# First GLU tile of a hybrid decoder layer: three chunks summed together, and another order of ScalarE's and VectorE's work around it

### What does this kernel compute?

```python
hn = rmsnorm(h, norm_mix_g)                 # rows of 1024
z = hn @ w_in + b_in                        # w_in is 1024 x 2048
za, zg, zu, zv = split(z, [512, 1024, 1536])
a = za * jax.nn.sigmoid(zg)                 # GLU, 512 channels
a = causal_depthwise_conv(a, conv_w, conv_b)
```

### What was edited?

In the first tile the gate and value sums of three chunks (six banks) are advanced together over the first six q; two banks for the transposes of blocks 4 and 5 are taken ahead of them. After those transposes each of the six sums gets its last two q and is closed, one bank after another. Blocks 6 and 7 are transposed after the fourth chunk, as before. ScalarE does the squares and the `finish` of blocks 6 and 7 ahead of the first tile's four sigmoids, and VectorE scales these blocks ahead of the first tile's products.

```diff
@@ -533,7 +533,10 @@
         i.then_inc(b.full, 1)
 
     def transposes(ring, key, src):
-        b, n = ring.take(*key)
+        transposes_in(ring.take(*key), src)
+
+    def transposes_in(taken, src):
+        b, n = taken
         if n:
             pe.wait_ge(b.out, n)
         pv = b.b16()
@@ -559,24 +562,30 @@
 
     def glu_first():
 
-        four = []
-        for c in range(2):
+        early = [k.r1.take("A1", 4 + s) for s in range(2)]
+        six = []
+        for c in range(3):
             for nm, c0 in (("g", 512), ("a", 0)):
                 b, n = k.r1.take("glu", 0, nm, c)
                 if n:
                     pe.wait_ge(b.out, n)
-                four.append((b, c0 + c * 128))
+                six.append((b, c0 + c * 128))
         for q in range(8):
             if q == 6:
 
-                A1(1, 0)
-                A1(1, 1)
+                for s in range(2):
+                    pe.wait_ge(k.hs.sem, k.hs.count(0, 4 + s))
+                    transposes_in(early[s], rows(rows1(k, 4 + s)))
             if q % 2 == 0:
                 pe.wait_ge(k.ld_win["q%d" % (q // 2)], 16)
-            for b, c0 in four:
-                i = pe.matmul(b.f32(), lhsT=k.w_glu[:, q, c0:c0 + 128], rhs=hn1(q, 0), start=(q == 0), stop=(q == 7))
-                if q == 7:
-                    i.then_inc(b.full, 1)
+            if q < 6:
+                for b, c0 in six:
+                    pe.matmul(b.f32(), lhsT=k.w_glu[:, q, c0:c0 + 128], rhs=hn1(q, 0), start=(q == 0), stop=False)
+
+        for b, c0 in six:
+            for q in (6, 7):
+                i = pe.matmul(b.f32(), lhsT=k.w_glu[:, q, c0:c0 + 128], rhs=hn1(q, 0), start=False, stop=(q == 7))
+            i.then_inc(b.full, 1)
 
     def glu_gate(t, c):
         b, n = k.r1.take("glu", t, "g", c)
@@ -609,10 +618,10 @@
                 pe.wait_ge(k.tr_x[4 * t + s - 8], 16)
         if t == 0:
             glu_first()
-        for c in range(2 if t == 0 else 0, 4):
+        for c in range(3 if t == 0 else 0, 4):
             glu_gate(t, c)
             glu_value(t, c)
-            if t == 0 and c == 3:
+            if t == 0:
                 A1(1, 2)
                 A1(1, 3)
             if t == 2 and c == 2:
@@ -921,15 +930,13 @@
     square1(4)
     square1(5)
     finish(0, 4, 6)
-
-    act.wait_ge(k.ld_vec, 16)
-    sigmoid(0, 0)
-    sigmoid(0, 1)
-    sigmoid(0, 2)
     square1(6)
     square1(7)
     finish(0, 6, 8)
-    sigmoid(0, 3)
+
+    act.wait_ge(k.ld_vec, 16)
+    for c in range(4):
+        sigmoid(0, c)
     for g in range(8, 12):
         square1(g)
     finish(0, 8, 12)
@@ -1280,13 +1287,13 @@
     transposed1(4)
     transposed1(5)
     dve.wait_ge(k.ld_vec, 16)
+    scaled1(6)
+    scaled1(7)
     glu(0, 0)
     glu(0, 1)
-    glu(0, 2)
-    scaled1(6)
-    scaled1(7)
     transposed1(6)
     transposed1(7)
+    glu(0, 2)
     glu(0, 3)
     for t in range(1, NT1):
         for c in range(4):
```

### Where does the old version spend its time?

The page is one execution under the profiler, slowest core; times in us unless marked ns, Lnnn a source line. Parts: engine busy times, 40 slices in busy tenths (PEclk is TensorE's granted clock), DMA queues, the critical chain, the costliest instruction groups (busy, mean ns, idle before and its releaser), DMA issues.

```text
span 884.1 us, 12507 instructions; the slowest of 8 cores (876.1 to 884.1 us)
## 1 busy us (share of the span) xinstructions
PE 824.0 (93%) x4192; PEld 398.4 (45%) x4192; DVE 441.0 (50%) x676; ACT 294.5 (33%) x573; POOL 73.6 (8%) x81
## 2 busy tenths in 40 slices
PE   1888999999999589999999999999999999999995
PEld 1333694444467234443444444444444444444442
DVE  2366566788855447774833323332333233334557
ACT  3373136567873334442311111111111111114454
POOL 6001003274000000000010000100000000000000
PEclk9988959999999899999999999999999999999998
DMA  8982374007895994454687000470000910001124
GB/s 188 257 229 48 48 120 73 1 1 119 168 150 89 152 170 72 74 96 83 112 127 118 1 0 1 59 121 1 1 0 1 143 37 1 1 1 49 48 96 191
DMA packets 84542, 71.78 MB, mean 81 GB/s; under 512 B 60512, under 2 KB 68704, under 8 KB 84224
## 3 DMA queue, kind: packets, MB, share of 16 engines
q0 software_dynamic: 20608, 40.01, 26.9%
q1 hardware_dynamic: 63872, 30.96, 15.3%
HBM read 82.01 MB, written 8.39 MB: 102 GB/s over the span
## 4 chain that ended last, share of the span: by engine, by line
PE 85%; DMA 6%; DVE 4%; issue 2%; ACT 1%; POOL 1%; DVEq 0%; ACTq 0%; POOLq 0%; SPq 0%
PE psB L532 39%; PE psA L532 38%; DMA sb_w_glu<-w_in 4%; DMA sb_PT<-sb_P 2%; PE psB L655 1%; PE psA L656 1%; PE psB L656 1%; PE psA L655 1%; PE psA L757 1%; PE psB L757 1%; DVE sb_hs1w L1204 1%; ACT sb_junk L879 1%; DVE sb_tbd L1265 0%; DVE sb_h L1422 0%; DVE sb_a L1222 0%
## 5 line engine op out<-in xcount | busy, mean ns | idle before, releaser
L1422 DVE TENSOR_TENSOR sb_h<-psB,sb_h 128x512 f32<-128x512 f32 x111 | 75.7, 689 | 79.2 <-PE psB L532 79.2
L879 ACT ACTIVATE sb_junk<-sb_h 128x1024 bf16<-128x1024 f32 x63 | 66.5, 1055 | 80.8 <-DVE sb_h L1422 64.4
L532 PE MATMUL psA<-sb_hnT,sb_wg 128*128 128x512 bf16 x360 | 85.0, 379 | 1.5 <-DMA sb_hnT<-sb_hs 1.5
L532 PE MATMUL psB<-sb_wd,sb_hmid 128*128 128x512 bf16 x357 | 85.2, 379 | 1.1 <-DVE sb_hmid L1555 1.1
L1555 DVE TENSOR_TENSOR sb_hmid<-psB,sb_sg 128x512 bf16<-128x512 f32 x44 | 30.4, 691 | 111.1 <-PE psB L532 107.7
L1555 DVE TENSOR_TENSOR sb_hmid<-psA,sb_sg 128x512 bf16<-128x512 f32 x44 | 30.4, 691 | 110.1 <-PE psA L532 99.7
L1128 ACT ACTIVATE sb_sg<-psA 128x512 f32<-128x512 f32 x45 | 26.8, 597 | 172.4 <-PE psA L532 172.4
L1128 ACT ACTIVATE sb_sg<-psB 128x512 f32<-128x512 f32 x43 | 25.7, 597 | 172.8 <-PE psB L532 171.6
L532 PE MATMUL psB<-sb_hnT,sb_wu 128*128 128x512 bf16 x352 | 83.2, 379 | 0.0
L532 PE MATMUL psA<-sb_hnT,sb_wu 128*128 128x512 bf16 x352 | 83.1, 379 | 0.0
L532 PE MATMUL psA<-sb_wd,sb_hmid 128*128 128x512 bf16 x347 | 82.9, 379 | 0.0
(11 more groups left out here) (184 smaller groups left out, 1003.2 us busy)
## 6 DMA issues: line engine op xcount, KB each, us to landing
out<-sb_yb SPq DMA_DIRECT2D x15, 512.0 KB, 2.7
sb_h<-x SPq DMA_DIRECT2D x8, 512.0 KB, 13.1
sb_h<-x POOLq DMA_DIRECT2D x8, 512.0 KB, 38.9
sb_wg<-ffn_w_gate_up POOLq DMA_DIRECT2D x2, 1536.0 KB, 15.0
sb_wu<-ffn_w_gate_up POOLq DMA_DIRECT2D x2, 1536.0 KB, 24.4
sb_wd<-ffn_w_down POOLq DMA_DIRECT2D x2, 1536.0 KB, 32.6
sb_wg<-ffn_w_gate_up POOLq DMA_DIRECT2D x2, 1280.0 KB, 13.1
sb_wu<-ffn_w_gate_up POOLq DMA_DIRECT2D x2, 1280.0 KB, 20.9
```

The lines of the kernel that those rows point to most:

```text
L532: i = pe.matmul(out, lhsT=l, rhs=r, start=(j == 0), stop=(j == m - 1))
L879: i = act.activation(out=junk[:], in_=k.h[:, g, :], func=AF.Square, accum_out=k.stat_t[:, si, g:g + 1])
L1422: i = dve.tensor_tensor(out=k.h[:, g, hf * 512:(hf + 1) * 512], in0=b.f32(), in1=k.h[:, g, hf * 512:(hf + 1) * 512], op=ALU.add)
```

### What were the times without the change?

| | |
|---|---|
| time, median of 3 runs | 886.26 us (885.76 to 887.72) |
| the profiled execution | 885.15 us; span of its slowest core 884.1 us |
| spans of the 8 cores | 876.1 to 884.1 us |
| TensorE busy | 824.0 us (93%) |
| VectorE busy | 441.0 us (50%) |
| ScalarE busy | 294.5 us (33%) |
| chain that ended last, by engine | PE 85%, DMA 6%, DVE 4%, issue 2% |
| of it DMA sb_w_glu<-w_in | 4% |
| mean granted TensorE clock | 0.964 |

### Did it help?

Change in run time: -0.65%.

The kernel with the change takes 881.24 us (median; 886.34 us for the kernel before on the same chip): ratio 0.9935, 95% interval 0.992 to 0.9951, so 5.8 us less (4.3 to 7.1). Runs in which the cores of a die were granted a lower clock (one of 904.32 us here) are left out of the ratios, not out of the medians.

A forecast was written before the change was run, and what follows sets the result against it. The prediction took the first GLU tile and the gap behind it to bound the kernel; rows 6 and 7 taken first start tile 2 5.5 us earlier, carried whole to the end: 880.8 us, range 877.5 to 884.5.

The forecast's parts named there:

- The first tile's sums: First GLU tile: 36 matmuls ahead of w_glu's last quarter end near 34.7 us; the tile's matmuls end at 42.2 instead of 46.4.
- this alone is worth nothing: TensorE's earlier end of tile 1 gains nothing, since tile 2 starts at 50.66 us on the copies of rows 6 and 7.
- Blocks 6 and 7: Ahead of tile 2: land near 35 us, squares and finish near 37.8, scaled to 40.3; tile 2 near 45, 5.5 us earlier.
- The clock: Start of tile 2: the shorter idle may spare some half-speed matmuls (9.95 us for 32); no gain was put on it.
- nothing later hangs on a fixed landing: From tile 2 to the end: no later stage waits on a fixed landing, so the 5.5 us carry through.
- 5.5 us carried from tile 2's start to the end: Whole kernel: tile 2's earlier start, 5.5 us, is taken through to the end, for 880.8 us.

### Why was the prediction right?

The forecast was 880.8 us by an earlier start of tile 2; the kernel took 881.24. The main cause is the order of ScalarE's and VectorE's work: with blocks 6 and 7 taken ahead of the first tile's gates and products, and TensorE's program left as it was, the kernel took 0.9927 (0.9902 to 0.9952) of the time before, 6.5 us less, as with the whole change (0.9935, 0.992 to 0.9951). The three-chunk sums alone gave 0.998 (0.9967 to 0.9992). No run changed the order of only one of the two engines; in the trace before, VectorE's scaling of blocks 6 and 7 waits for ScalarE (1.48 us). The mechanism was right up to the start of tile 2; from there to the end the right number is partly luck.

- **The first tile's sums.** Forecast: 36 matmuls ahead of the last quarter, their ends at full clock, done at 42.2 us. Measured: the block 6 and 7 transposes follow the last sum at 42.15. Right, and so nearly was the claim that this alone is worth nothing: with the sums alone TensorE waits 3.9 us for block 6 and tile 2 starts at 50.13 instead of 50.66. The 1.8 us (0.7 to 2.9) that they do gain were left out.
- **Blocks 6 and 7.** Forecast: in near 35 us, squares and finish near 37.8, scaled to 40.3, tile 2 near 45, 5.5 us earlier. Measured: block 7's square at 35.43, scaling from 37.57 to 40.05, tile 2 at 44.50; over the eight cores tile 2 starts 5.5 us earlier, counted from each core's first matmul with w_glu. Every step of this sum came within 0.7 us; each was a duration read from a row, and the only load in it was read with its own issue and landing.
- **The clock.** Forecast: the shorter idle may spare half-speed matmuls in tile 2, counted as nothing. Measured: 32 matmuls in 7.07 instead of 9.95 us, at a granted clock of 1.00 instead of 0.50 in its first 5 us. With the new order alone this is more than half of the gain up to the halo rows (2.9 of 5.0 us on the slowest cores). Over all cores TensorE was busy at half clock for 16.9 us between its first matmul with w_glu and the convolution before, 9.0 with the whole change, 9.9 with the order alone and 12.2 with the sums alone. At half the speed that is, as an estimate, 4.0 of the 7.1, 3.5 of the 5.6 and 2.4 of the 2.9 us by which the convolution starts earlier: a term left at nothing was the larger part.
- **The step that failed: "nothing later hangs on a fixed landing".** Tile 2's end comes 9 us earlier (about 58.4 instead of 67.35), and tile 3's rows (blocks 8 to 11, transposed by DMA) do not follow. With VectorE scaling these blocks in one go the wait at tile 3 stayed (4.5 us on average over the cores, 3.9 with the change alone); holding back 1.5 MB of loads cut it to 1.0. On the slowest core of the whole change the first two of the four transposes took 7.2 us, and the issue of the second held SyncE for 4.39, so that the last was issued 2.6 us after its rows were scaled; with the loads held back the four took 3.3 us. They share the DMA engines with loads that drain until about 58 us. The Trainium skill, page "DMA: Bandwidth & Descriptors", section "Queues, rings and completion order", says that a DMA engine takes turns between the queues it has work for, a packet at a time; the trace agrees in so far as both queues move in the same microseconds (468 and 190 packets from 51 to 56 us). That the turns are what makes a transpose slow no run shows.
- **Why the sum came out all the same.** The halo rows stand behind VectorE, and the wait for them shrinks by about what the wait at tile 3 adds (means over the cores: 3.6 and 0.0 before, 0.5 and 3.9 after), so both can't be lost. Nor does the time follow the start of tile 2: with the order alone it comes 2.6 us earlier, with the whole change 5.5, and the time is the same within the intervals. So 5.5 us carried from tile 2's start to the end was the right number by a wrong path; the waits behind, the clock and the way from the convolution to the end came out to about the same.

What stays open: one execution of each kernel shows the convolution 1.5 us earlier with the whole change than with the order alone, which the timed runs can't tell apart. And of the 7.1 us that the convolution starts earlier with the whole change, the profiled execution keeps 4.6 at the last matmul (means over the cores), the timed runs 5.8. The kernel with the sums alone, whose convolution starts only 2.9 us earlier, shows a longer way from there to the end too (770.8 us against 768.7 before and 771.3 after, means), so it isn't the size of the head start. By the same estimate most of it is the clock: on this way TensorE was busy at half clock for 32.9 us before, 36.9 with the whole change and 35.4 with the sums alone, which makes 2.0 of the 2.6 us and 1.3 of the 2.1. Why the granted clock is low for longer there no run settles.

### What carries over to other kernels?

Find what the next stage waits for before making the present stage faster: here the engines in between that did the wrong work first (ScalarE's gates and VectorE's products ahead of the next tile's rows) were worth 6.5 us, the fuller TensorE 1.8 alone and nothing that could be timed on top. When a stage moves earlier, ask of each of its later inputs whether it moves too: loads still draining are shared ground with every DMA that is issued into them, so a transfer's duration from a quieter time (3.1 us) does not hold there (7 us), and its issue may hold up the ones behind it (4.39 us). An idle gap of TensorE can cost twice, once as time and once as matmuls at half clock behind it; here the second was, by estimate, more than half of what reached the convolution.

### What did the runs show of the hardware that was not expected?

- The same transpose of a 128x1024 bf16 block by DMA landed after 3.1 to 3.3 us on quiet engines, and after 7.2 to 9.5 us while another queue kept them 96% busy, though in those 5 us the transposes themselves moved only 0.05 to 0.06 MB. SyncE's instruction that issues one took 1.2 to 1.3 us in the quiet, and for the second of the four 4.39 and 4.95 beside the loads.
- Waits of similar length ahead of the halo rows left the clock at either level: after 2.84 us on core 7 of the kernel after, the next 8 matmuls with w_glu took 1.90 us (granted clock 1.00 from 76.2 to 79.0); after 2.26 us on core 0 with the order alone they took 3.14 (0.61 from 75.5 to 79.0).
